# Where the bias of attention scores is added: identity product on TensorE, or an add on VectorE

**Profiler page.** One profiled execution on the slowest core, in us unless ns is written; L12 is line 12 of the kernel. 1 busy time (PEld: TensorE's weight loads), 2 busy tenths in 40 slices (PEclk: granted clock), 3 DMA queues, 4 the chain that ended last, 5 costly groups with the idle time before them and its releaser, 6 DMA issues.

```text
span 2003.8 us, 34646 instructions; the slowest of 8 cores (2001.3 to 2003.8 us)
## 1 busy us (share of the span) xinstructions
PE 1917.4 (96%) x11572; PEld 998.0 (50%) x11764; DVE 870.7 (43%) x1738; ACT 745.7 (37%) x1517; POOL 300.7 (15%) x353
## 2 busy tenths in 40 slices
PE   6989999999999999998889999999999999999998
PEld 2554444446554444443455555545555545455544
DVE  2554422385562243118454443227757621333226
ACT  4774421363322333004676442116543322332112
POOL 3011102230001200113302110123000012000110
PEclk9999999999999999999999999999999999999999
DMA  8815564244434543427731445322653334434312
GB/s 177 145 29 109 99 119 73 49 82 73 78 64 79 96 84 64 85 53 206 141 61 34 95 90 106 70 37 44 113 118 57 64 58 75 85 64 73 66 22 95
DMA packets 40435, 166.78 MB, mean 83 GB/s; under 512 B 6328, under 2 KB 10936, under 8 KB 28728
## 3 DMA queue, kind: packets, MB, share of 16 engines
q0 software_dynamic: 23936, 137.44, 38.7%
q1 hardware_dynamic: 16328, 27.12, 4.4%
HBM read 290.96 MB, written 11.80 MB: 151 GB/s over the span
## 4 chain that ended last, share of the span: by engine, by line
PE 86%; DVE 4%; issue 4%; ACT 3%; DMA 2%; POOL 1%; DVEq 0%; ACTq 0%; SPq 0%; POOLq 0%
PE pb L1172 23%; PE pb L1183 23%; PE pb L1252 9%; PE pb L1230 8%; PE pb L1222 7%; PE pb L1208 4%; PE pb L1162 3%; PE pb L1057 3%; DVE nT L1471 1%; DMA wr<-w_q 1%; PE pb L1084 1%; PE pb L1092 1%; PE pb L1241 1%; DVE ad L1593 1%; PE pb L1194 1%
## 5 line engine op out<-in xcount | busy, mean ns | idle before, releaser
L1172 PE MATMUL pb<-nT,wr 128*128 128x512 bf16 (+1 forms) x2503 | 475.1, 346 | 5.8 <-ACT rstd L1343 1.8
L1183 PE MATMUL pb<-arena,wr 128*128 128x512 bf16 (+1 forms) x2513 | 469.4, 346 | 2.5
L1183 PEld LDWEIGHTS pb<-arena,wr 128*128 128x128 bf16 x2560 | 229.0, 98 | 241.7
L1172 PEld LDWEIGHTS pb<-nT,wr 128*128 128x128 bf16 x2560 | 228.0, 98 | 238.4 <-issue 3.1
L1555 DVE TENSOR_TENSOR arena<-ad 128x512 bf16<-128x512 f32 x320 | 198.8, 639 | 298.7 <-ACT ad L1402 298.6
L1402 ACT ACTIVATE ad<-pb 128x512 f32<-128x512 f32 x320 | 163.5, 531 | 278.6 <-PE pb L1172 273.5
L1268 ACT ACTIVATE sq<-hT 128x512 bf16<-128x512 f32 (+1 forms) x178 | 100.9, 569 | 274.6 <-DVE hT L1566 262.6
L1564 DVE TENSOR_TENSOR tp<-pb,rstd 128x512 f32<-128x512 f32 (+1 forms) x80 | 48.9, 611 | 340.8 <-PE pb L1183 335.1
L1230 PE MATMUL pb<-nT,wr 128*128 128x512 bf16 (+1 forms) x934 | 189.4, 346 | 1.3
L1222 PE MATMUL pb<-wr,nT 128*128 128x384 bf16 x1088 | 181.2, 329 | 3.6 <-ACT arena L1423 2.5
L1252 PE MATMUL pb<-arena,wr 128*128 128x512 bf16 (+1 forms) x944 | 177.4, 348 | 3.9 <-DVE arena L1646 1.9
(11 more groups left out here) (160 smaller groups left out, 1760.5 us busy)
## 6 DMA issues: line engine op xcount, KB each, us to landing
wr<-w POOLq DMA_DIRECT2D x72, 1024.0 KB, 9.0
wr<-w_v POOLq DMA_DIRECT2D x16, 768.0 KB, 8.2
wr<-w_u POOLq DMA_DIRECT2D x16, 768.0 KB, 7.3
wr<-w_x POOLq DMA_DIRECT2D x16, 768.0 KB, 7.0
yT<-hT SPq DMA_DIRECT2D x34, 256.0 KB, 2.4
hT<-xT SPq DMA_DIRECT2D x32, 256.0 KB, 4.5
wr<-w_g POOLq DMA_DIRECT2D x8, 1024.0 KB, 9.1
wr<-w_q POOLq DMA_DIRECT2D x4, 1024.0 KB, 14.5
```

Of the source, the lines that this page charges most:

```text
L1172: ins = pe.matmul(out[:, 0:n], w[:, kc, f % 4 * 128:(f % 4 + 1) * 128], nT[:, kc, t0:t0 + n], start=(kc == 0), stop=(kc == 7))
L1183: ins = pe.matmul(out[:, 0:n], w[:, f, :], hidg[gi][:, f, :], start=(i == 0), stop=(i == 31))
```

**Old kernel.**

| what | value |
|---|---|
| time, median of 3 runs | 2005.56 us |
| time of the profiled execution | 2005.02 us |
| its span on the slowest core, first to last instruction | 2003.8 us |
| spans of the 8 cores | 2001.3 to 2003.8 us |
| PE busy | 1917.4 us, 96% |
| DVE busy | 870.7 us, 43% |
| ACT busy | 745.7 us, 37% |
| chain of waits: share of PE, DVE, ACT | 86%, 4%, 3% |
| identity products of prompt scores (L1084) | 128 of 512 columns |
| identity products of sample scores (L1115) | 8 of 512 columns |
| score products of the prompt (L1092) | 512 of 128 columns |
| VectorE reciprocal of a normalisation (L1514), mean of one | 178 ns |
| VectorE product of spatial weights (L1532), mean of one, two in all | 1218 ns |

**Computes.**

```python
s = jnp.einsum('bnqkgd,bnskd->bnkgqs', q, k, preferred_element_type=jnp.float32)
s = s * (HEAD_DIM ** -0.5)
s = s - alibi_slopes()[:, :, None, None] * dist[None, None]
s = jnp.where(valid[None, :, None, None, None, :], s, NEG_INF)
...
e = jnp.exp(s - m)
probs = e / (jnp.sum(e, axis=-1, keepdims=True) + jnp.exp(sink - m))
return jnp.einsum('bnkgqs,bnskd->bnqkgd', probs.astype(v.dtype), v)
```

**Patch.** Score steps of query tiles 4 to 7 and of the sample ("biased") have no identity product. Their score products start the bank, VectorE adds the bias to it in place, and ScalarE's exponential waits for that add instead of the product. In addition the scores of two heads against one key tile are one product of 256 columns, for all tiles.

```diff
--- before.py
+++ after.py
@@ -196,6 +196,11 @@
         if i >= 4 and units[i - 4][1] == 3:
             out.append(([("tr", st, units[i - 4][0])], 1024))
     return out
+
+
+def biased(s):
+
+    return s[0] == "ss" or s[0] == "sc" and s[2] >= 4
 
 
 def sample_bundles(st):
@@ -502,6 +507,7 @@
 TOK_RS = {}
 RAW = Count()
 SG = Count()
+SB = Count()
 WLAST = {}
 WBLOCKS = []
 WSLOT = {}
@@ -617,6 +623,8 @@
             if st == NST - 1 and s[2] != "h" and s[3] >= TPS - 1:
                 NV.mark(s)
         elif k == "sc":
+            if biased(s):
+                SB.mark(s)
             take(s, [4, 5] if s[2] < 4 else [4, 5, 2])
             PU[s] = (pu // 2 % 4, pu % 2)
             PUREL[s] = holder.get(PU[s])
@@ -731,6 +741,13 @@
     nvs0 = dout("nvs0", [4, 96, 256])
     gvs = dout("gvs", [128, 3072])
 
+    def score_bias(s):
+
+        if s[0] == "ss":
+            return bias4[:, 4 + (s[3] == 0), :].unsqueeze(1).to_broadcast([128, 4, 128])
+        pbi = 2 if s[1:3] == (0, 0) else 0
+        return bias4[:, pbi:pbi + 2, :].rearrange("p a b -> p (a b)").unsqueeze(1).to_broadcast([128, 2, 256])
+
     es = ExitStack()
 
     def sem(name):
@@ -846,6 +863,7 @@
     nvst = sem("v_staged")
     pzs = sem("sample_cleared")
     kvi = sem("kv_cleared")
+    sbs = sem("score_biased")
 
     wl = [sem(f"w_loaded{i}") for i in range(NWB)]
     xl = [[sem(f"x_loaded{gi}_{c}") for c in range(8)] for gi in range(3)]
@@ -1079,17 +1097,17 @@
                     pe.wait_ge(kvi, 2 + 3 * st)
                 if t == 0 and st == 1 and first("halo"):
                     pe.wait_ge(halos, 2)
-                pbi = 2 if (st == 0 and t == 0) else 0
                 out, done = bank(s)
-                pe.matmul(out[:], identb[:], bias4[:, pbi:pbi + 2, :].rearrange("p a b -> p (a b)").unsqueeze(1).to_broadcast([128, 2, 256]), start=True, stop=False)
+                if not biased(s):
+                    pe.matmul(out[:], identb[:], score_bias(s), start=True, stop=False)
+                c = (g // 2) * 4 + 2 * half
                 for hl in range(2):
-                    c = (g // 2) * 4 + 2 * half + hl
-                    evicted(head_job("qp", st, gi_of(st, t), c))
-                    for kt in range(2):
-                        if t - 1 + kt >= 0 or st == 0:
-                            evicted(kjob(st, t - 1 + kt, g))
-                        o = hl * 256 + kt * 128
-                        ins = pe.matmul(out[:, o:o + 128], kv_of(st, t - 1 + kt, g)[0], qview(st, c, t * 128, 128), start=False, stop=(hl == 1 and kt == 1))
+                    evicted(head_job("qp", st, gi_of(st, t), c + hl))
+                by_tile = out[:].rearrange("p (h k q) -> p k h q", h=2, k=2)
+                for kt in range(2):
+                    if t - 1 + kt >= 0 or st == 0:
+                        evicted(kjob(st, t - 1 + kt, g))
+                    ins = pe.matmul(by_tile[:, kt], kv_of(st, t - 1 + kt, g)[0], qview(st, slice(c, c + 2), t * 128, 128), start=biased(s), stop=biased(s) or kt == 1)
                 ins.then_inc(done, 1)
             elif k == "pv":
                 _, _, t, g = s
@@ -1112,16 +1130,15 @@
                     pe.wait_ge(kcl, 80)
                 out, done = bank(s)
                 c0 = g // 2 * 4
-                pe.matmul(out[:], identb[:], bias4[:, 4 + (kt == 0), :].unsqueeze(1).to_broadcast([128, 4, 128]), start=True, stop=False)
                 evicted(head_job("qp", st, gi_of(st, t), c0))
                 if kt:
                     evicted(kjob(st, t, g))
-                    ins = pe.matmul(out[:].rearrange("p (h q) -> p h q", h=4), kz[:, g, t * 128:(t + 1) * 128], qview(st, slice(c0, c0 + 4), t * 128, 128), start=False, stop=True)
+                    ins = pe.matmul(out[:].rearrange("p (h q) -> p h q", h=4), kz[:, g, t * 128:(t + 1) * 128], qview(st, slice(c0, c0 + 4), t * 128, 128), start=True, stop=True)
                 else:
                     oq = out[:].rearrange("p (h b q) -> p h b q", h=4, b=4)
                     for b4 in range(4):
                         lo = t * 128 + 32 * b4
-                        ins = pe.matmul(oq[:, :, b4, :], kcz[:, b4, g * 128:(g + 1) * 128], qview(st, slice(c0, c0 + 4), lo, 32), start=False, stop=(b4 == 3))
+                        ins = pe.matmul(oq[:, :, b4, :], kcz[:, b4, g * 128:(g + 1) * 128], qview(st, slice(c0, c0 + 4), lo, 32), start=True, stop=True)
                 ins.then_inc(done, 1)
             elif k == "spv":
                 _, _, g = s
@@ -1381,7 +1398,10 @@
                     act.wait_ge(full[pvb], FULL[PUREL[s]])
                 if k == "ss" and s[3] == 0:
                     act.wait_ge(pzs, 2)
-                act.wait_ge(full[b], FULL[s])
+                if biased(s):
+                    act.wait_ge(sbs, SB[s])
+                else:
+                    act.wait_ge(full[b], FULL[s])
                 n = 256 if k == "sc" else 128
                 for i in range(512 // n):
                     h = 4 * s[3] + 2 * s[4] + i if k == "sc" else 4 * s[2] + i
@@ -1500,6 +1520,14 @@
                         o = khal[lo:hi, g, :] if gi == "h" else kz[lo:hi, g, t0:t0 + n]
                         ins = dve.scalar_tensor_tensor(o, x[lo:hi, :], cnt[lo:hi, CN_QK + 1:CN_QK + 2], ri[lo:hi, :], ALU.mult, ALU.mult)
                 ins.then_inc(ev[b], 1)
+            elif k in ("sc", "ss") and biased(s):
+                b, use = BANK[s]
+                if SB[s] == 1:
+                    dve.wait_ge(bl, 16)
+                dve.wait_ge(full[b], FULL[s])
+                bias = score_bias(s)
+                x = pb[b][:].rearrange("p (a b) -> p a b", b=bias.shape[2])
+                dve.tensor_tensor(x, x, bias, ALU.add).then_inc(sbs, 1)
             elif k in ("pv", "spv"):
                 g = s[3] if k == "pv" else s[2]
                 ot = otok[oslot(st, s[2])] if k == "pv" else otok2
```

**Estimate beforehand.** TensorE, busy 96% of the span, was taken to bound the kernel, with VectorE becoming the limit in the first stage. From 2005.6 us, 3 us lost there and 4 us kept in the second gave about 2004 us, range 1990 to 2020.

**After the run.** The edit cost 1.0% of the run time.

| | before | after |
|---|---|---|
| time, median of four runs | 2006.28 us | 2026.07 us |
| time of the profiled execution | 2005.02 us | 2024.89 us |
| its span on the slowest core | 2003.8 us | 2023.9 us |
| mean granted TensorE clock, by core | 0.992 to 0.993 | 0.984 to 0.985 |

The ratio is 1.0103, 95% interval 1.0091 to 1.0115: the change is slower by 1.0%, some 20 us (19.8 us between the medians). One of the four runs before fell in a slower state of the chip (2336.74 us), and this ratio and all that follow compare fast runs alone. The forecast was 2004 us with a range up to 2020 us.

The account below looks back on a forecast made before the run.

Parts of the forecast that it names:

- An identity product holds TensorE for 0.22 us, and 72 of them free 15.8 us: Score banks of tiles 4 to 7 in both stages and of the sample: dropping 72 identity products frees 15.8 us of TensorE.
- Two heads per product bring nothing: Score products of all tiles: joining two heads leaves the number of columns as it was, so it was given no gain.
- An add takes 0.69 us, 32 of them bring 22 us: First stage, tiles 4 to 7: 32 bias adds bring VectorE 22 us on top of 31.9 us busy in 60 us.
- VectorE becomes the limit where they lie: First stage, tiles 4 to 7: VectorE fills up, so the 7 us freed are lost again, with some 3 us more.
- 58 of 60 us: First stage, tiles 4 to 7: VectorE's 31.9 us busy, 22 us of adds and 4 us of gaps in normalisation triples.
- a small loss in one and a gain in the other: Tiles 4 to 7: some 3 us lost in the first stage, about 4 of 9 us freed kept in the second.
- The start is worst: First stage's start: two 1.2 us spatial-weight products precede the first adds, and TensorE already idles 4 of 12 us; no separate size.
- The other side: Both stages: full, in-order VectorE holds banks, ScalarE evicts MLP products late, about 10 us a stage, 2024 us; no separate chance.

**Why the prediction was wrong.**

The change makes the kernel 1.0% slower (ratio 1.0103, 1.0091 to 1.0115; 2006 to 2026 us); forecast was 2004 us (the sum as written, 2005.6 + 3 - 4, gives 2004.6), in a range of 1990 to 2020. **The main cause is the order of VectorE's work, not its amount.** The add put VectorE between TensorE's scores and ScalarE's exponential. VectorE's next adds stood behind the square of an MLP product, which waited for ScalarE's relu, which stood behind the exponentials, which waited for the adds before. With the square moved behind the next two adds, and not one operation removed, the time went from 2026 to 2010.7 us. The same move without the adds gave nothing (ratio 0.9985, 0.9959 to 1.0012). The rest of the loss comes from the adds of query tile 4, where VectorE was busy 10.74 of 11.8 us and TensorE's clock fell to half: with tile 4's 16 adds left out as well, the kernel took 1997.2 us.

Point by point:

- **An identity product holds TensorE for 0.22 us, and 72 of them free 15.8 us.** The size was right, and most of it comes out where the rest allows. With tile 4 kept on its identity products and the squares moved, the kernel took 1997.2 us, 0.5% less than before the change. In the stretch of tiles 5 to 7 between output and MLP products TensorE was busy 43.8 us instead of 49.2 in the first stage, 5.4 us less for 24 products, against 24 x 0.22 = 5.3. The stretch itself took 44.6 us instead of 49.7, and in the second stage 65.8 instead of 70.3, 5.1 and 4.5 us of 5.3 and 7.0. Part of that is the order and not the products: with the squares moved and all identity products kept, the stretches took 48.9 and 69.7 us, and against that the gain is 4.3 and 3.9 us.
- **Two heads per product bring nothing.** Right: alone it gave 0.9998 (0.9987 to 1.0009).
- **An add takes 0.69 us, 32 of them bring 22 us.** The duration was right, the term too large. Two adds in a row took 1.29 us, so they started 0.60 us apart, and 24 adds raised VectorE's busy time in the stretch of tiles 5 to 7 from 23.85 to 38.19 us, 0.60 us each. With 19 us in place of 22 the sum comes to 55 of 60 us. I had told latency from what it holds for TensorE's product, and not for VectorE's add.
- **"VectorE becomes the limit where they lie", since 58 of 60 us add up.** This is the step that failed. In the first stage's stretch of tiles 5 to 7 between output and MLP products VectorE was busy 38 of 58.5 us, 65%; with the squares moved and tile 4 left as before the same operations fitted into 44.6 us, 84% busy. I had added busy time and found it full, and so took the cost for what does not fit, 3 us. The cost was a serial round of up to 4.12 us, in which TensorE had about 2.4 us of work. The stretches grew by 8.8 and 5.8 us in the two stages, where I had expected a small loss in one and a gain in the other; moving the squares alone shortened them by 11.1 and 7.6 us.
- **The start is worst.** Right in place, and there the busy time bears out the argument from VectorE's capacity: from the products of the spatial weights to the first output product VectorE was busy 10.74 of 11.8 us. This stretch went from 7.4 to 11.8 us, and its like in the second stage lost 3.7. I had put no number on it and counted it within the 3 us. It measured 8.1 us. With tile 4 left on identity products the kernel took 2016.5 us instead of 2026.
- **The clock** was no term of the sum. In tile 4 TensorE stood idle for 3.42 us, was granted 0.50 from 112 to 124 us, and the first products behind tile 4 ran at half speed. The kernels with and without tile 4's adds (squares moved in both) do the same work in the stretch behind it; it took 47.4 us at a mean clock of 0.94 and 44.6 at 1.00 in the first stage, 68.5 at 0.96 and 65.8 at 1.00 in the second. So nearly 3 us of each stage's loss is tile 4's, paid in the stretch behind it (3.9 and 2.8 us with the squares at their old place). Within tile 4 the share of the clock and that of VectorE were not separated.
- **The other side.** Half of the mechanism was named, as the strongest rival: ScalarE waits for biased scores and so evicts the MLP products late, 10 us a stage, 2024 us. Measured: 2026 us. It rested on a full VectorE, which was not there, and it lacked the step that closes the circle, the square that waits for that late eviction ahead of the next adds. It held nothing for tile 4 or the clock either, so that its total comes within 2 us of the measured time is partly luck. I weighed it low because the busy shares looked like the better evidence.

**What to carry to other kernels.**

When an operation is put on a second engine in the middle of a path, write down what stands in front of it in that engine's own queue, and what that in turn waits for. If the chain comes back to the path, the round can be as long as the sum of its members on both engines, whatever their busy shares: here 4.12 us with VectorE busy 65%. The repair can be free: let the operation that waits for the other engine go behind those that the other engine waits for. Keep such work out of stretches that have nothing to fill TensorE with: here its clock fell in tile 4, and the stretch behind took nearly 3 us longer as well. And tell busy time from duration on every engine in the sum, as two adds of 0.69 us took 1.29 us together.

**What the runs showed of the hardware.**

- In 4 us with TensorE busy 0.70 us (it then had no work for 3.42 us on end) the clock was granted at 0.71 on average, then at 0.50 for 12 us, although TensorE was busy 2.3 to 3.2 of each 4 us in them. Before the change TensorE was busy 8 of 12 us around the same place (104 to 116 us), and the clock stayed at 1.00.
- An add on VectorE that reads and writes the same bank of 512 fp32 columns takes 0.69 us, as long as one out of a bank that adds to a tile in SBUF (0.69 us). Two of them in a row took 1.29 us, so the second started 0.60 us after the first.
- 128x512 products back to back started 0.216 us apart on a core of eight busy ones (eight in 1.89 us, the last of which takes 0.379).
